# Last recurrence round of a hybrid decoder: three weight subtractions in front of the state steps, 20 projection products moved forward

## What was changed

On VectorE the subtractions of the weight tiles 5, 6 and 7 (in the places X3, mW4 and X4) now all follow that of tile 4, in the place mW3, which comes before the state steps S1 to S7 of the last round. On TensorE the last round issues eight products, not four, behind PS6, eight behind AS, and eight behind the turn yt. The 28 behind Y stay 28. The order of the products among themselves and their number, 192, stay as they were, so 74 instead of 94 of the first seven contraction tiles are left for after the last step.

```diff
-        WO_BEHIND = {"BX": 6, "PS0": 6, "PS1": 6, "PS2": 6, "PS3": 6, "PS4": 6, "PS5": 6, "PS6": 4, "Y": 28}
+        WO_BEHIND = {"BX": 6, "PS0": 6, "PS1": 6, "PS2": 6, "PS3": 6, "PS4": 6, "PS5": 6, "PS6": 8, "AS": 8, "Y": 28, "yt": 8}
@@ VectorE @@
                 if j < NR:
                     step(e, j)
-                elif e in WO_LO:
+                elif e == WO_LO[4]:
+                    for n in range(4, KT):
+                        c_lo(n)
+                elif e in WO_LO[:4]:
                     c_lo(WO_LO.index(e))
```

## The program it belongs to

```python
# layer 0: RWKV-7 time mix, then SwiGLU; layer 1: sliding-window attention, then SwiGLU
rkv = jnp.einsum('btjc,jcd->btjd', xm[:, :, :3], w_rkv)
# 16 heads of 64; the state S is 64x64 for each head
#   S_t = S_{t-1} diag(decay_t) + (S_{t-1} a_t) b_t^T + v_t k_t^T ;  y_t = S_t r_t
y = wkv7_scan(rh, decay, kh, vh, -kk, kk * ah)
mu = jnp.mean(y, -1, keepdims=True)
var = jnp.mean(jnp.square(y - mu), -1, keepdims=True)
y = ((y - mu) * lax.rsqrt(var + GN_EPS)).reshape(Bsz, T, C)
y = y * lnx_w.astype(f32) + lnx_b.astype(f32)
bonus = jnp.sum(rh * kh * r_k.astype(f32), -1, keepdims=True) * vh
y = (y + bonus.reshape(Bsz, T, C)).astype(x.dtype)
h = (y * g) @ w_o                       # the projection
x = x + rmsnorm(h, norm_g[i, 1])
h = swiglu_ffn(rmsnorm(x, norm_g[i, 2]), w_gate_up[i], w_down[i])
x = x + rmsnorm(h, norm_g[i, 3])
```

## Baseline

| | |
|---|---|
| time before, median of 3 | 1137.92 us (1137.41 to 1141.14) |
| the profiled execution | 1142.38 us, span of its slowest core 1140.6 us, the others' 1125.1 to 1139.8 us |
| TensorE matmul busy | 999.3 us (88%), 14546 instructions |
| VectorE busy | 647.9 us (57%) |
| ScalarE busy | 548.5 us (48%) |
| GpSimd busy | 287.8 us (25%) |
| chain that ended last | PE 66%, issue 14%, DVE 7%, POOL 6%, ACT 6%, DMA 1% |
| the last round and the projection | about 675 to 714.5 us of the span |

### Its profile

How to read it: one execution, slowest core, us unless ns; L and a number is a source line. 1 busy time by engine, 2 the same in 40 slices (tenths; PEclk the granted TensorE clock), 3 DMA queues, 4 the chain that set the end, 5 groups by cost and what they waited for, 6 DMA issues and landing times.

```text
span 1140.6 us, 33246 instructions; the slowest of 8 cores (1125.1 to 1140.6 us)
## 1 busy us (share of the span) xinstructions
PE 999.3 (88%) x14546; PEld 861.8 (76%) x14546; DVE 647.9 (57%) x999; ACT 548.5 (48%) x1044; POOL 287.8 (25%) x297
## 2 busy tenths in 40 slices
PE   4999999999577888777877779899999989799997
PEld 2847777877466666666666668799999989599997
DVE  3781214032467877787875553865565674656554
ACT  3134335222276777766765460544444443445553
POOL 0000111022345445545453321322232221210000
PEclk8999999999689999999998889999999999899999
DMA  8413443510301102113114033255655633357991
GB/s 261 146 59 114 163 161 134 178 71 38 103 29 52 62 20 78 50 32 77 41 41 138 25 95 109 67 175 187 185 182 182 189 128 114 108 186 251 330 328 70
DMA packets 45039, 141.41 MB, mean 124 GB/s; under 512 B 4768, under 2 KB 6944, under 8 KB 44896
## 3 DMA queue, kind: packets, MB, share of 16 engines
q1 hardware_dynamic: 39360, 119.29, 32.8%
q0 software_dynamic: 5392, 19.89, 4.5%
q10 hardware_dynamic: 144, 0.11, 0.0%
HBM read 121.97 MB, written 17.30 MB: 122 GB/s over the span
## 4 chain that ended last, share of the span: by engine, by line
PE 66%; issue 14%; DVE 7%; POOL 6%; ACT 6%; DMA 1%; DVEq 0%; POOLq 0%; ACTq 0%
PE ps L778 63%; POOL SP L727 3%; PE ps L939 2%; DVE Wc L1976 1%; DMA h<-xT 1%; POOL XT L721 1%; POOL Kc L717 1%; DVE y L2114 1%; DVE xn L2135 1%; ACT XT L1562 1%; ACT XT L1565 1%; POOL T L696 1%; DVE X L1972 1%; DVE T L2024 1%; ACT T L1626 0%
## 5 line engine op out<-in xcount | busy, mean ns | idle before, releaser
L1665 ACT ACTIVATE cwh<-ring 128x1024 fp32r<-128x1024 f32 x108 | 112.3, 1055 | 106.3 <-PE ps L778 106.2
L778 PE MATMUL ps<-xhl,cwh 128*128 128x256 f32 x768 | 143.1, 287 | 2.6 <-POOL xhl L755 1.4
L2073 DVE TENSOR_TENSOR cwl<-ring,cwh 128x1024 fp32r<-128x1024 f32 x86 | 104.5, 1232 | 57.2 <-ACT cwh L1665 54.2
L778 PEld LDWEIGHTS ps<-xhl,cwh 128*128 128x128 f32 x768 | 121.1, 194 | 5.0 <-DVE xhl L2132 2.4
L778 PE MATMUL ps<-xhl,cwl 128*128 128x256 f32 x384 | 109.4, 285 | 0.0
L727 POOL TENSOR_SCALAR SP<-S,pend 128x64 f32<-128x64 f32 x112 | 61.5, 549 | 118.9 <-DVE S L1989 100.9
L1837 DVE TENSOR_TENSOR wl<-wst,wh 128x1024 fp32r<-128x1024 f32 x16 | 21.8, 1359 | 117.8 <-ACT wh L1448 114.9
L762 POOL TENSOR_TENSOR cwl<-ring,cwh 128x1024 fp32r<-128x1024 f32 x22 | 52.9, 2405 | 128.6 <-ACT cwh L1665 128.6
L778 PE MATMUL ps<-xh,wh 128*128 128x512 f32 x256 | 81.9, 401 | 0.0
L778 PE MATMUL ps<-xl,wh 128*128 128x512 f32 x256 | 79.4, 391 | 0.0
L778 PE MATMUL ps<-xh,wl 128*128 128x512 f32 x256 | 79.0, 390 | 0.0
(11 more groups left out here) (265 smaller groups left out, 2353.2 us busy)
## 6 DMA issues: line engine op xcount, KB each, us to landing
ring<-wt SPq DMA_DIRECT2D x134, 512.0 KB, 4.9
wst<-wt SPq DMA_DIRECT2D x26, 512.0 KB, 3.6
craw<-wt SPq DMA_DIRECT2D x26, 512.0 KB, 6.1
kv_scratch<-ost POOLq DMA_DIRECT2D x16, 512.0 KB, 2.9
wa_scratch<-ost POOLq DMA_DIRECT2D x16, 512.0 KB, 2.9
T<-wa_scratch SPq DMA_DIRECT2D x16, 256.0 KB, 4.1
vin<-kv_scratch SPq DMA_DIRECT2D x16, 256.0 KB, 3.1
T_b<-wa_scratch SPq DMA_DIRECT2D x16, 256.0 KB, 3.1
```

The source lines that it names most:

```text
L778: return pe.matmul(o, a, b, start=start, stop=stop, skip_group_check=True)
L1665: act.activation(c_hi_tile(n), loaded_tile(n), ACT.Copy).then_inc(cw_hi, 1)
L2073: dve.tensor_tensor(c_lo_tile(n), loaded_tile(n), c_hi_tile(n).bitcast(F32), ALU.subtract).then_inc(cw_lo, 1)
```

## Measured

Run time stayed within half a per cent, down by 0.34%.

The changed kernel takes 1136.88 us (median of 23 runs) against 1140.00 us for the kernel before (23 runs beside it). The ratio is 0.9966, with a 95% interval of 0.9953 to 0.998: 3.9 us faster, between 2.3 and 5.4 us. The medians are of all 23 runs, some of them slowed on one half of the chip, and the ratio compares only the others.

What follows compares the result with a forecast made beforehand. Behind the last round's chain across TensorE, VectorE and GpSimd, TensorE alone was taken to bound the kernel. Terms 1.0 + 1.2 + 2.4 - 0.2 = 4.4 us gave 1133.6 us, 8 in 10 between 1130.8 and 1137.2.

Steps and rivals of the forecast that it cites:

- The fill: Projection products at the end on TensorE: 20 of the 94 left now run in earlier pauses, taking 2.4 us off.
- The clock: TensorE's read-out and the 28 products behind it: filling TensorE removes most of the drop to 0.72, about 1.2 us.
- the state chain with the sum and the read-out behind it: Last round: moving three subtractions into VectorE's idle time brings the last state about 1.0 us earlier; chain about 1.0 us.
- all that overfills: TensorE's pauses in the last round: the 20 moved products overfill them in places, costing some 0.2 us.
- The feared outcome: Final projection: clock falls later, 74 products run at 0.21 us each, costing 6.7 us, ending at 1140.2 us; slower 0.06.

## Afterwards

### Why the prediction was right, with one term mis-sized

The main cause is that TensorE, which bounds the kernel in the last round and the projection, no longer waits there. From the first state step of the last round to the first copy of the projection's result (the stretch, below) the change takes 3.97 us off (30.51 to 26.54 us, mean of the cores), and the kernel became 3.9 us faster (2.3 to 5.4 us). 2.7 us of it are pauses of TensorE, 2.74 us before and 0.08 us after; 1.2 us are the clock, which no longer falls to half in the read-out.

The forecast of 1133.6 us was 4.4 us off a kernel before of 1137.92 us (3 runs); beside the changed kernel it took 1140.00 us. What can be compared is the gain, 4.4 us forecast and 3.9 us measured.

Point by point:

- **The fill, forecast as 2.4 us: 2.39 us.** The prediction said that 20 products of 0.12 us would leave the run of products at the end. The leg from the last zl to the first copy went from 11.02 to 8.63 us.
- **The clock, forecast as 1.2 us: 1.23 us.** The prediction said that filling TensorE would take most of the drop away. The clock fell in this stretch on seven of eight cores before, and on none after (one profiled execution of each kernel). The one core that kept it before needed 29.28 us, 1.2 us less than the mean. Moving the products alone kept the clock on all cores, moving the subtractions alone kept it too, and so did three useless matmuls put into the longest pause of the kernel before, the 1.10 us before the read-out. So more than one repair brings this term, and it comes only once. All three shorten that pause, but the pause alone does not explain the drop: on the core that kept its clock it was as long, and elsewhere in the kernel before a pause of 1.28 us left the clock at full speed, while it fell behind four pauses of 0.38 to 0.81 us, 7.4 us after the last one of 1 us or more. Why that one core kept its clock stays open. The Trainium skill's page "TensorE: Matmul & The Clock Gate", section "What's actually happening", says that the clock follows how busy TensorE has been recently; the runs agree, each kernel with fewer pauses than the 2.74 us of before having stayed at 1.00.
- **The step that was mis-sized: the state chain with the sum and the read-out behind it, forecast as about 1.0 us net, measured 0.3 us.** The prediction had the last state come about 1.0 us earlier and took only a few tenths back for the products in front of the read-out, and 0.2 us for all that overfills. The last state did come 0.94 us earlier (seven steps took 8.01 us before, 7.07 us after): two of the three subtractions had each held up a step, through GpSimd, whose scaling beside one takes 1.35 us and otherwise 0.44 us, and the third had held up the sum. But the products in front cost 0.93 us. Four more of them ahead of the sum make it come 1.50 us behind the last step, where it came after 1.02 us with the subtractions moved alone (1.33 us before). Eight in front of the read-out delay it by 0.45 us: with those eight taken out the first reduction followed the sum after 2.52 us, with them after 2.97 us. That leaves 0.94 - 0.17 - 0.45 = 0.32 us. The eight behind the turn overfill nothing: the leg from the end of the normalization to the last zl takes 3.79 us, and 3.80 us on the core that kept its clock before. So the sum is 2.39 + 1.23 + 0.32 = 3.94 us, and not 4.4 us.
- **The parts were added as if independent, and they are not.** Both draw on the same pauses of 2.74 us and on the same drop of the clock. The products alone took the stretch to 26.87 us, the subtractions alone to 28.03 us, both to 26.54 us: 3.64 and 2.48 us alone, 3.97 us together. Beside the products, moving the subtractions is worth 0.33 us, not 1.0 us, because TensorE is then busy with products while the state steps are late: pauses of only 0.23 us were left with the products moved alone.
- **The feared outcome, that the clock falls later and makes the remaining products slow, did not come.** It was 1.00 from the first state step to the first copy on all cores. In the steps right behind the copy, which take 16.4 us at full clock, it fell on two cores before and on three after, which costs those cores 1.4 to 2.6 us; the runs give no reason to count that to the change.

GpSimd's slow scaling is worth a look of its own: 1.35 us beside a subtraction with two inputs in SBUF, 0.44 us without. The Trainium skill's page "GPSIMD Engine Reference", section "1. Specifications", says that GpSimd shares its SBUF interfaces with VectorE and contends with such instructions; the trace agrees, with 1.35 us against 0.44 us.

What stays open: with the eight products in front of the read-out put back to the end, the stretch is 0.5 us longer than in the change (27.06 us), and yet the whole kernel took 0.993 (0.9906 to 0.9954) and 0.9952 (0.9925 to 0.9979) of before, no worse than the change. In these two runs the clock fell in the 16.4 us of work behind the first copy on one and on none of the cores, in the other kernels on two to six of them. Whether that is chance or hangs on the pause was not settled, and it was not compared side by side with the change.

### What to carry to other kernels

Where one engine bounds a stretch, first take its busy time over exactly that stretch: what is left is all that any reordering can win at a given clock, here 2.74 us, and gains of parts that fill the same pauses must be held against that sum, not added. Independent work put into a pause costs what it overfills, so a pause is filled by its measured length (eight products of 0.12 us in a pause of 0.64 us delayed the read-out by 0.45 us and still paid, since they left the end). Pauses that are each 1.1 us or shorter came before every drop of TensorE's clock in this stretch, and there each of three different repairs, all of which shortened the longest pause, brought that part back, once.

### What the runs showed of the hardware

- TensorE's granted clock fell to 0.50, 1.2 GHz, in the read-out of the kernel before on seven of eight cores, although none of TensorE's pauses there is longer than 1.10 us (0.17, 0.46 and 1.10 us stand before the fall). Three matmuls (1.56 us) in the longest pause kept it at 1.00, 2.4 GHz, on all eight; so did moving the subtractions, which left 1.64 us of pauses in the stretch.
- A single pause of 1.28 us earlier in that kernel left the clock at 1.00; it fell behind four pauses of 0.61, 0.81, 0.38 and 0.72 us that followed each other.
- GpSimd's scaling of a 128x64 tile took 1.35 us beside one of VectorE's 1.22 us subtractions and 0.44 us without.
- At half clock the products followed each other by 0.21 us instead of 0.12 us.
- The legs of a stretch repeat to 0.03 us from core to core as long as the clock is the same, while the spans of cores differ by 12 us and more: a difference of 0.3 us is readable in a leg and not in the kernel's time.
